# Storing the weight matrices in HBM in the order of their loads

## The diff under test

The host stores every weight matrix in the order in which it is loaded. Before, a partition's share of a gate or up load was 8 runs of 256 floats (1 KB), one from each of 8 rows of the matrix, and its share of a down load 2 runs of 1024 floats (4 KB). After it, the share is one run of 2048 floats (8 KB) in either case. For the mixer's input the load's run is 8 KB (8.25 KB for one load) within a row of all ten loads. The first gate load stays in three parts, of 2, 2 and 4 KB for each partition. Loads, buffers, order and waits stay as they are.

```diff
+MIX_COLUMNS = ((COL_K, PAIR), (COL_V + PAIR, VALF), (COL_Q, PAIR), (COL_Q + PAIR, PAIR),
+               (COL_POOL, PAIR), (COL_V, PAIR), (COL_CC, PAIR), (COL_CH, PAIR), (COL_CB, PAIR),
+               (COL_K + PAIR, PAIR))
...
-            def columns(w, col, width=PAIR):
-                return w.rearrange("(k p) f -> p k f", p=P)[:, :, col:col + width]
-
-            def rows(w, chunk):
-                return w.rearrange("(c p) d -> p c d", p=P)[:, chunk:chunk + 2, :]
-
-            def load(n, src, chunks):
+            def load(n, src):
...
-                sp.dma_start(dst.rearrange("p (c f) -> p c f", c=chunks), src).then_inc(loaded, 16)
+                sp.dma_start(dst, src).then_inc(loaded, 16)
...
                 if kind == "down":
-                    load(base + n, rows(w_out, 2 * g), 2)
+                    load(base + n, w_out[g])
                 else:
-                    load(base + n, columns(w_in, g * PAIR + (F if kind == "up" else 0)), KD)
+                    load(base + n, w_in[g + (GROUPS if kind == "up" else 0)])
...
-                sp.dma_start(raw[:, 0, cols].rearrange("p (k f) -> p k f", f=PAIR),
-                             columns(w1_in, 0)[:, ks, :]).then_inc(first_loaded[part], 16)
+                sp.dma_start(raw[:, 0, cols], w1_in[0][:, cols]).then_inc(first_loaded[part], 16)
...
-                load(n, columns(wm_in, col, VALF if n == N_VF else PAIR), KD)
+            at_col = 0
+            for n in range(N_K0, N_FFN2):
+                width = KD * MIX_COLUMNS[n - N_K0][1]
+                load(n, wm_in[:, at_col:at_col + width])
+                at_col += width
...
-                sp.dma_start(out_w[i][:, :, :], rows(wm_out, chunk)).then_inc(out_w_loaded[i], 16)
+                sp.dma_start(out_w[i][:, :, :].rearrange("p c d -> p (c d)"), wm_out[chunk // 2])\
+                    .then_inc(out_w_loaded[i], 16)
...
+    def column_tiles(w):
+        return w.reshape(KD, P, -1, PAIR).transpose(2, 1, 0, 3).reshape(-1, P, KD * PAIR)
+
+    def row_tiles(w):
+        return w.reshape(-1, 2, P, D).transpose(0, 2, 1, 3).reshape(-1, P, 2 * D)
```

More of the change, by code:

```diff
@@ L407, in _ @@
                 load_ffn(0, n, w1_in, w1_out)
-            for n, col in ((N_K0, COL_K), (N_VF, COL_V + PAIR), (N_Q0, COL_Q), (N_Q1, COL_Q + PAIR),
-                           (N_POOL, COL_POOL), (N_V0, COL_V), (N_CC, COL_CC), (N_CH, COL_CH),
-                           (N_CB, COL_CB), (N_K1, COL_K + PAIR)):
-                load(n, columns(wm_in, col, VALF if n == N_VF else PAIR), KD)
+            at_col = 0
[3 more added lines that the diff above has]
+                at_col += width
             for n in range(EARLY2):
@@ L1654 @@
     x = np.asarray(inputs["x"])[0]
-    shared = {
-        "w1_in": np.asarray(inputs["w_ffn1_in"])[0], "w1_out": np.asarray(inputs["w_ffn1_out"])[0],
-        "wm_in": np.asarray(inputs["w_mix_in"])[0], "wm_out": np.asarray(inputs["w_mix_out"])[0],
+    def column_tiles(w):
+        return w.reshape(KD, P, -1, PAIR).transpose(2, 1, 0, 3).reshape(-1, P, KD * PAIR)
+    def row_tiles(w):
+        return w.reshape(-1, 2, P, D).transpose(0, 2, 1, 3).reshape(-1, P, 2 * D)
+    mix = np.asarray(inputs["w_mix_in"])[0].reshape(KD, P, -1).transpose(1, 0, 2)
+    shared = {
+        "w1_in": column_tiles(np.asarray(inputs["w_ffn1_in"])[0]),
+        "w1_out": row_tiles(np.asarray(inputs["w_ffn1_out"])[0]),
+        "wm_in": np.concatenate([mix[:, :, col:col + width].reshape(P, -1)
+                                 for col, width in MIX_COLUMNS], axis=1),
+        "wm_out": row_tiles(np.asarray(inputs["w_mix_out"])[0]),
         "w_pool": np.asarray(inputs["w_pool"])[0],
-        "w2_in": np.asarray(inputs["w_ffn2_in"])[0], "w2_out": np.asarray(inputs["w_ffn2_out"])[0],
+        "w2_in": column_tiles(np.asarray(inputs["w_ffn2_in"])[0]),
+        "w2_out": row_tiles(np.asarray(inputs["w_ffn2_out"])[0]),
     }
```

## The computation

```python
def _swiglu(h, w_in, w_out):
    gate, up = jnp.split(h @ w_in, 2, axis=-1)
    return (jax.nn.silu(gate) * up) @ w_out

def reference(...):
    x = x + 0.5 * _swiglu(_rmsnorm(x, norm_ffn1), w_ffn1_in, w_ffn1_out)   # 1024 x 5632, 2816 x 1024
    x = x + _hybrid_mixer(_rmsnorm(x, norm_mix), w_mix_in, ..., w_mix_out) # 1024 x 2568, 1024 x 1024
    x = x + 0.5 * _swiglu(_rmsnorm(x, norm_ffn2), w_ffn2_in, w_ffn2_out)
    return _rmsnorm(x, norm_final)
```

## Baseline

| | before |
|---|---|
| time, median of 3 | 1011.24 us |
| span of the profiled execution (core 6, the slowest) | 1009.1 us |
| spans of the 8 cores | 1002.9 to 1009.1 us |
| TensorE busy | 986.4 us, 98% |
| VectorE busy, ScalarE busy | 546.9 us, 294.2 us |
| read from HBM by the core | 88.87 MB |
| DMA packets, of them under 2 KB | 65394, 57120 |

### Its profile

One profiled execution on the slowest core, in us unless ns is written; L12 is line 12 of the kernel. 1 busy time (PEld: TensorE's weight loads), 2 busy tenths in 40 slices (PEclk: granted clock), 3 DMA queues, 4 the chain that ended last, 5 costly groups with the idle time before them and its releaser, 6 DMA issues.

```text
span 1009.1 us, 11310 instructions; the slowest of 8 cores (1002.9 to 1009.1 us)
## 1 busy us (share of the span) xinstructions
PE 986.4 (98%) x4930; PEld 834.2 (83%) x4930; DVE 546.9 (54%) x538; ACT 294.2 (29%) x293; POOL 7.3 (1%) x21
## 2 busy tenths in 40 slices
PE   8999999999999999999999999999999999999886
PEld 6788888888888888888888888888889998769885
DVE  5563633536236254263352633625856785889776
ACT  5431112011102021020201111102444634686654
POOL 0000000000000000000000000000020000000000
PEclk9999999999999999999999999999999999999999
DMA  8221210302102112021030210301202430699991
GB/s 259 76 84 43 84 42 1 126 1 67 59 1 91 35 35 91 1 83 42 1 125 1 84 42 1 110 15 44 84 9 58 152 120 7 217 300 303 295 314 73
DMA packets 65394, 90.13 MB, mean 89 GB/s; under 512 B 1760, under 2 KB 57120, under 8 KB 65344
## 3 DMA queue, kind: packets, MB, share of 16 engines
q1 hardware_dynamic: 64848, 88.41, 28.2%
q0 software_dynamic: 352, 0.73, 0.2%
q10 hardware_dynamic: 144, 0.26, 0.1%
HBM read 88.87 MB, written 0.52 MB: 89 GB/s over the span
## 4 chain that ended last, share of the span: by engine, by line
PE 84%; DMA 8%; DVE 4%; issue 1%; ACT 1%; SPq 1%; ACTq 0%; DVEq 0%
PE ps L1258 80%; DMA raw<-in_w_in 7%; DMA raw<-in_w_out 2%; DVE w_cols L789 1%; PE ps L1421 1%; DVE pt L789 1%; PE ps L1485 0%; SPq L381 0%; PE ps L1423 0%; PE ps L1284 0%; DVE minus_max L1087 0%; PE ps L1506 0%; DVE w_b L789 0%; PE ps L1487 0%; DVE y_parts L783 0%
## 5 line engine op out<-in xcount | busy, mean ns | idle before, releaser
L1258 PE MATMUL ps<-xg,w_a 128*128 128x512 f32 x1248 | 289.1, 390 | 2.2 <-DVE xg L792 2.2
L1258 PEld LDWEIGHTS ps<-xg,w_a 128*128 128x128 f32 x1248 | 233.8, 188 | 51.4 <-DVE xg L792 3.0
L1258 PE MATMUL ps<-xg,w_b 128*128 128x512 f32 x1056 | 245.4, 391 | 2.0 <-DVE w_b L789 2.0
L1258 PEld LDWEIGHTS ps<-xg,w_b 128*128 128x128 f32 x1056 | 199.1, 189 | 44.2 <-DVE w_b L789 2.4
L1258 PE MATMUL ps<-hid,w_o 128*128 128x512 f32 x960 | 219.2, 389 | 0.0
L1258 PEld LDWEIGHTS ps<-hid,w_o 128*128 128x128 f32 x960 | 180.2, 188 | 37.4
L783 DVE TENSOR_TENSOR tmp<-ps,r_rows 128x1024 f32<-128x1024 f32 x44 | 53.9, 1224 | 262.0 <-PE ps L1258 261.9
L863 DVE SCALAR_TENSOR_TENSOR xt<-ps,xt 128x1024 f32<-128x1024 f32 x88 | 106.4, 1221 | 44.0 <-PE ps L1258 44.0
L458 ACT ACTIVATE hid<-tmp 128x1024 fp32r<-128x1024 f32 x22 | 23.3, 1060 | 226.7 <-DVE tmp L783 226.7
L500 ACT ACTIVATE tmp<-tmp 128x1024 f32<-128x1024 f32 x22 | 23.3, 1060 | 188.3 <-DVE tmp L783 188.3
L783 DVE TENSOR_TENSOR tmp<-tmp 128x1024 f32<-128x1024 f32 x44 | 53.9, 1225 | 25.5 <-ACT tmp L500 24.8
(11 more groups left out here) (175 smaller groups left out, 692.8 us busy)
## 6 DMA issues: line engine op xcount, KB each, us to landing
raw<-in_w_in SPq DMA_DIRECT2D x43, 1024.0 KB, 13.1
raw<-in_w_out SPq DMA_DIRECT2D x22, 1024.0 KB, 9.0
raw<-in_wm_in SPq DMA_DIRECT2D x9, 1024.0 KB, 5.7
out_w<-in_wm_out SPq DMA_DIRECT2D x4, 1024.0 KB, 12.7
xt<-in_xt SPq DMA_DIRECT2D x7, 512.0 KB, 12.4
raw<-in_wm_in SPq DMA_DIRECT2D x1, 1056.0 KB, 5.6
xt<-in_xt SPq DMA_DIRECT2D x2, 256.0 KB, 4.4
raw<-in_w_in SPq DMA_DIRECT2D x2, 256.0 KB, 5.7
```

Source lines behind the costliest of these rows:

```text
L1258: ins = pe.matmul(dst, w_of(a, k), x_of(b, k), start=first and k == ks[0] and (a, b) == PASSES[0], stop=last and k == ks[-1] and (a, b) == ...
```

## Timing with the edit

New time over old: 0.9916, so faster.

| | before | after |
|---|---|---|
| time | 1010.9 us | 1002.9 us |
| ratio after / before, 95% interval | | 0.9916 (0.9898 to 0.9934) |
| span of the profiled execution | 1009.1 us (core 6) | 1001.7 us (core 7) |
| spans of the 8 cores | 1002.9 to 1009.1 us | 996.3 to 1001.7 us |
| DMA packets, of them under 2 KB | 65394, 57120 | 13938, 1824 |

What follows compares the result with a forecast made beforehand. The prediction took the DMA engines to bound FFN2 from about 880 to 984 us. Column loads 4.8 us, down loads 1 us and the start 0.5 us were taken as 6: 1011.2 - 6 = 1005.2 us, range 999.5 to 1011 us.

Steps and rivals of the forecast that it cites:

- What bounds the kernel: FFN2, about 880 to 984 us: DMA engines set the pace; before that loads hide behind TensorE, after it the tail is compute.
- The mechanism: FFN2 loads: same bytes in the same order, but runs lengthen from 1 KB (gate, up) and 4 KB (down) to 8 KB.
- The price of a load: FFN2: each column load shrinks by about 0.24 us, from 3.40 against 3.16 us of two lone loads; 20 loads, 4.8 us.
- 0.1 us forecast for the step from 4 to 8 KB: FFN2's 10 down loads may gain 0.1 us each by the prediction's estimate, 1 us in all.
- The DMA engines stay the limit: FFN2: TensorE's slack is more than the loads' gain, so the DMA engines remain the limit and nearly all arrives at the end.
- TensorE's slack: FFN2: 5.6 of 60 us, or about 9 us over the whole stretch from 880 to 984 us.
- its case for more: FFN2: if long runs also relieve the memory shared by all cores, TensorE's slack caps the gain near 11 us.
- The memory shared by all cores: FFN2: part of the limit may be shared memory that longer runs would not relieve, so the gain may be 2 us only.
- The start: Kernel start, where TensorE waits for its first weights: 0.5 us added to the gain.

## Review

### Why the prediction was right in direction and short in size

The main cause of the outcome: in FFN2 the gate and up weights are read in runs of 8 KB instead of 1 KB, which lifts each core's load rate from 303 to about 332 GB/s while all eight cores read, and the part of the kernel that waited for loads, from the issue of the mixer's output weights to the final store ("the stage"), shrinks from 143.0 to 134.26 us. There it stops, because TensorE, which had about 9 us of slack in the stage, has none left. With only FFN2's matrices changed the kernel took 1000.7 us and 0.9908 of the time before; with only its input matrix changed, 1002.4 and 1002.6 us and 0.9920.

The forecast was 1005.2 us, a gain of 6, and the time was 1002.9 us, a gain of 8 by the medians, inside the stated range.

- **What bounds the kernel.** That the loads set the pace from about 880 us, and that nothing before it gains, was right. The 811 us ahead of the stage did not move. With the old layout and a third less work for TensorE in FFN2, the loads still came at 302.5 GB/s and the stage shrank by 2.8 us only.
- **The mechanism.** That a longer run is cheaper was right. Tiles dense in HBM but read in 1 KB runs left the time at 1011.6 us (ratio 1.001, 0.9999 to 1.0021), so it is the run and not the place.
- **The price of a load, the term that was too small.** The prediction took 0.24 us for each of 20 column loads from two lone loads, one with 1 KB and one with 4 KB runs, and 0.1 us for each of 10 down loads: 5.8 us. In the busy stage a load of 1.049 MB took 3.44 us at 305 GB/s and takes 3.18 at 330 on the slowest cores, 0.26 us less; by the medians of all cores, 303.5 and 332 GB/s, it is 0.30 us less. That makes 7.8 to 9 us for 30 loads and 9.1 to 10.4 us for the 35 loads (31 of FFN2, 4 of the mixer's output) issued in the stage, an estimate from these rates. The stage gained 8.8 us. The forecast's parts add up to 6.3 us with 0.5 for the start, and it took 6.
- **Where that price came from.** Two lone loads are a weak base, and that they gave 0.24 us was in part luck. Taken over the lone loads of FFN1 on all eight cores, up to 64 of a kind in each execution (busy share times window, for 1.049 MB), a column load with 1 KB runs had a median of 3.3 us in three executions but of 3.9 and 4.2 us in two others, and one with 8 KB runs 3.0 us in two and 3.3 us in a third. The down loads' 4 KB runs had medians of 3.0 to 3.6 us, their 8 KB runs 2.9 to 3.2. So the 0.1 us forecast for the step from 4 to 8 KB is neither shown nor refuted; the kernel without that step spends the same 134.27 us in the stage, but there TensorE hides what the step may give.
- **"The DMA engines stay the limit."** This step failed. The prediction put TensorE's slack at about 9 us and the gain below it. The gain was 8.8 us, the slack was used up, and TensorE is the limit now: busy 46.0 of 46 us, no load in the chain, the same 134.26 us on every core. With a third of TensorE's work in the stage taken out, the new layout fell to 128.2 us, 12.0 us below the old layout with the same cut; part of that 12.0 may be the lower clock in the other kernel. And in one execution of the kernel whose first tile is stored as dense blocks, two cores at a granted clock of 0.81 took 145.6 us for the stage at the same rate of loads, where six cores took 134.3. So the size of the slack was read right, and its role as a cap was missed in the sum. The prediction named the cap in its case for more ("near 11 us", though its own slack was 9), and that case is nearer to what happened than its sum.
- **The memory shared by all cores.** The prediction feared that part of the limit is memory that longer runs can't relieve, leaving a gain of 2 us. The gain was not held to that: the rate of all eight cores together rose by a tenth, and with less work for TensorE it reached 338 GB/s. The other half of the fear, that something shared holds the rate, is borne out by the rates at the end of the loads. With the loads of its neighbour out of the way a core read its last down loads at 396 to 442 GB/s before the change (core 6, 982 to 985 us, runs of 4 KB) and at 410 to 442 after it (core 7, 975 to 978 us, runs of 8 KB); cores 1 and 5 came to 377 to 459 GB/s after the change, when cores 0 and 4 were done. A lone column load with 1 KB runs came to 379 to 386 GB/s in single microseconds (core 6, between 252 and 265 us). All of this is well above the 303 and 332 GB/s of the stage, so a busy share of 1.0 at 305 GB/s did not mean that the 16 DMA engines could move no more. Whether a short run costs its time in the engines or in what the cores share is open. The Trainium skill, HBM Reference, Specifications (TRN2), puts a core's share at about 358 GB/s when both cores of a pair stream; the traces agree as far as they go, since no core's rate in 924 to 965 us passed 341 GB/s in any profile.
- **The start.** The 0.5 us forecast there did not come. The first down load was issued at a median of 50.2 us against 48.6. The first gate tile, read in pieces of 2 and 4 KB out of rows 8 KB apart, goes with 174 to 194 GB/s on four cores between 8 and 12 us, where the kernel before had 285 to 306 on all; stored as dense blocks it goes with 261 to 326. The cost against before is not settled: the medians lie at 48.1 to 49.9 us in five executions with the old start, and at 50.2 and 48.5 in two with the new.

On the run length, the Trainium skill, DMA: Bandwidth & Descriptors, Specifications, gives 512 B as the least transfer for line rate. By that row alone the change would have brought nothing in the rate. The traces don't agree: with 1 KB runs for gate and up the sustained rate was 301.5 to 303.5 GB/s in three profiled kernels, with 8 KB runs 332 to 338 in four.

### What to carry to other kernels

Where a stage waits for streamed weights, a longer run is worth a price for each load times all loads of the stage. Take the price from many loads on all cores, as two lone ones can be off by more than the whole effect. Set beside it the slack of the next engine over the same stage: the smaller of the two is the gain, and here they lay so close (about 9 to 10 us and about 9) that the next engine became the limit. Making loads long where they hide behind compute changed nothing; a first load that is read in parts may be better stored by its parts, which gave an even start on all cores but no gain in time that these runs could tell.

### What the runs showed of the hardware

- The DMA engines' busy share did not tell a good layout from a bad one: 1.01 at 305 GB/s before, 0.99 at 330 GB/s after. Only the bytes in a given time did.
- Runs of 1 KB cost about a tenth of the sustained rate, 302 against 333 GB/s; between 4 and 8 KB on a third of the bytes lay 4 GB/s (329 and 333), less than the spread over the cores.
- A core whose neighbour (6 and 7) had finished its loads read at 396 to 442 GB/s before the change and at 410 to 442 after it; with all eight cores loading the median was 303 and 332.
- With the first tile read in pieces of 2 and 4 KB from rows 8 KB apart, the eight cores fell into two groups between 8 and 12 us, four at 174 to 194 GB/s and three at 342 or more, with one between; which core falls where changed between two executions (core 6 read 287 in one and 180 in the other, core 7 187 and 331). Why was not tried.
- With a third less to do in FFN2, TensorE's granted clock fell to 0.83 in the window with the slow loads (TensorE busy 29 of 41 us) and to 0.96 with the fast ones (34 of 41) on core 0. With all its work it was 1.00 on all cores after the change, and before it 1.00 on six and 0.96 on two. Microsecond by microsecond core 0 changed between 1.00 and 0.50 of the full clock, 2.4 and 1.2 GHz, in the first of these kernels.
- A granted clock of 0.81 throughout 924 to 965 us, on two cores of one execution, did not slow the loads (335 GB/s) and made the stage 11.3 us longer.
